# Moving one weight load behind the window load, and a set of small vector steps one place later, in a one-core decoder step

## What was changed

Two edits. On SP, the load of the z tile leaves its place between `win_k` and `slc_v` of round q, and stands, for the next round's tile, at the end of round q, behind `win_v` (its wait on `slot_used[3]` is the same one). On DVE, each small step of `cache_part` in rounds 5 to 7 moves one place later: step 0 from ahead of the wait for the cache pages to behind the first product, step 1 behind the first sum, step 2 behind the second product, step 3 behind the second sum and the wait that follows it.

```diff
                 load_window(q, 0, win_k, cache_full[2])
-                if q:
-                    load(3, 15 + q, I["w_in"][T_Z // 2 + q])
                 load_selected(1, 15 + q, q, slc_v)
                 sp.wait_ge(slot_used[2], 16 + q)
                 load_window(q, 1, win_v, cache_full[3])
+                if q < 3:
+                    load(3, 16 + q, I["w_in"][T_Z // 2 + q + 1])
...
             def cache_part(i, beside=lambda j: None):
 
-                beside(0)
                 dve.wait_ge(cache_full[3], 16 * PAGES * (i + 1))
...
                     def linked(ins):
                         link(ins)
-                        beside(2 * v + 1)
+                        beside(2 * v)
...
                     if v == 0:
                         link(ins)
-                        beside(2)
+                        beside(1)
                     else:
                         ins.then_inc(slot_used[3], 1)
                         dve.wait_ge(slot_used[3], i + 6)
+                        beside(3)
```

## What the kernel has to compute

```python
ada = c @ w_ada + b_ada                       # 6 vectors of 2048 for every sequence
h = rmsnorm(x) * (1 + sc1) + sh1
q, kv, nsa_gate, dn_qkv, dn_a, dn_b, dn_z, merge = split(h @ w_in)
q = rope(rmsnorm(q)); kc = rmsnorm(kc); ks = rope(rmsnorm(ks)); kw = rope(rmsnorm(kw))
# samples read 1024 past positions of a paged cache (8 pages each) and 512 of a window
ck = rope(compress(kc_all)); cv = compress(vc_all)     # 32 positions with weights, stride 16
p_cmp = softmax(q @ ck); imp = overlap(p_cmp)          # picks blocks of 64 positions
o = g0 * (p_cmp @ cv) + g1 * attend(selected blocks) + g2 * attend(window)
o_dn = gated_delta(conv(dn_qkv), ...) * silu(dn_z)
x = x + gt1 * ((g_nsa * (o @ w_br_a) + g_dn * (o_dn @ w_br_b)) @ w_out)
x = x + gt2 * peer(rmsnorm(x) * (1 + sc2) + sh2)       # experts, by far the longest part
```

## Where the time went without the edit

| | |
|---|---|
| median of 3 runs | 3127.99 us |
| the profiled execution's own time | 3127.99 us |
| its span in the profile | 3125.1 us |
| mean granted TensorE clock, share of full speed | 0.956 |
| PE busy | 93% |
| DVE busy | 54% |
| ACT busy | 31% |
| stages around the change | 323 to 403 us, and 580 to 736 us |

### Profiler output for the unedited kernel

The page is one execution under the profiler, slowest core; times in us unless marked ns, Lnnn a source line. Parts: engine busy times, 40 slices in busy tenths (PEclk is TensorE's granted clock), DMA queues, the critical chain, the costliest instruction groups (busy, mean ns, idle before and its releaser), DMA issues.

```text
span 3125.1 us, 42601 instructions
## 1 busy us (share of the span) xinstructions
PE 2895.7 (93%) x16484; PEld 2440.7 (78%) x16484; DVE 1675.5 (54%) x2748; ACT 954.3 (31%) x1257; POOL 18.6 (1%) x21
## 2 busy tenths in 40 slices
PE   4799998887688899997999999999999999999999
PEld 2587786666586686997988888888888888888887
DVE  0345564415423200655359877777655666666665
ACT  1001012312120210333311355555433444444443
POOL 0000000000000000000000000000000000000000
PEclk8899998998796899998999999999999999999999
DMA  9677655464110667553434565656986888878884
GB/s 397 254 260 248 235 230 193 158 201 174 61 55 34 257 253 304 208 190 135 162 140 172 181 227 216 228 216 229 370 330 248 295 290 288 285 282 290 293 292 171
DMA packets 192810, 707.21 MB, mean 226 GB/s; under 512 B 21942, under 2 KB 137270, under 8 KB 156086
## 3 DMA queue, kind: packets, MB, share of 16 engines
q1 hardware_dynamic: 181030, 671.96, 58.6%
q0 software_dynamic: 2304, 16.78, 1.4%
q10 hardware_dynamic: 9360, 16.85, 1.4%
HBM read 662.82 MB, written 51.09 MB: 228 GB/s over the span
## 4 chain that ended last, share of the span: by engine, by line
PE 87%; DVE 5%; DMA 4%; SPq 2%; ACT 1%; issue 1%; DVEq 0%; ACTq 0%
PE psum L572 16%; PE psum L1098 12%; PE psum L1148 7%; PE psum L1147 7%; PE psum L1149 7%; PE psum L1099 6%; PE psum L1057 5%; PE psum L973 3%; PE psum L974 3%; PE psum L975 3%; DMA ring<-in_w_ada 3%; PE psum L551 2%; PE psum L1078 2%; PE psum L738 1%; PE psum L790 1%
## 5 line engine op out<-in xcount | busy, mean ns | idle before, releaser
L2113 DVE TENSOR_TENSOR w_lo<-ring,w_hi 128x1024 fp32r<-128x1024 f32 x464 | 545.3, 1220 | 196.7 <-ACT w_hi L1519 196.4
L1098 PE MATMUL psum<-h_both,w_hi 128*128 128x512 f32 x1664 | 593.1, 399 | 1.2 <-DVE h_both L2129 1.2
L572 PE MATMUL psum<-hT,ring 128*128 128x264 f32 x2304 | 535.9, 394 | 10.7 <-DVE xT L1907 5.5
L572 PEld LDWEIGHTS psum<-hT,ring 128*128 128x128 f32 x2304 | 443.7, 194 | 98.5 <-issue 16.2
L1099 PE MATMUL psum<-h_both,w_lo 128*128 128x256 f32 x1664 | 466.0, 280 | 0.0
L1519 ACT ACTIVATE w_hi<-ring 128x1024 fp32r<-128x1024 f32 x464 | 451.9, 1045 | 32.8 <-ACT CK L1506 25.6
L1147 PE MATMUL psum<-w_hi,acts 128*128 128x512 f32 x1024 | 398.5, 389 | 0.0
L1149 PE MATMUL psum<-w_hi,acts 128*128 128x512 f32 x1024 | 398.4, 389 | 0.0
L1148 PE MATMUL psum<-w_lo,acts 128*128 128x512 f32 x1024 | 398.3, 389 | 0.0
L1098 PEld LDWEIGHTS psum<-h_both,w_hi 128*128 128x128 f32 x1664 | 312.7, 188 | 79.4 <-issue 7.9
L1099 PEld LDWEIGHTS psum<-h_both,w_lo 128*128 128x128 f32 x1664 | 313.1, 188 | 0.0
(11 more groups left out here) (424 smaller groups left out, 3632.5 us busy)
## 6 DMA issues: line engine op xcount, KB each, us to landing
ring<-in_w_peer_u SPq DMA_DIRECT2D x64, 2048.0 KB, 8.2
ring<-in_w_peer_v SPq DMA_DIRECT2D x64, 2048.0 KB, 7.8
ring<-in_w_ada SPq DMA_DIRECT2D x48, 2048.0 KB, 11.5
ring<-in_w_in SPq DMA_DIRECT2D x42, 2048.0 KB, 7.8
arena<-gelu_scratch SPq DMA_DIRECT2D x64, 512.0 KB, 8.5
arena<-route_w SPq DMA_DIRECT2D x64, 512.0 KB, 9.4
ring<-in_cache_cmp SPq DMA_DIRECT2D x64, 256.0 KB, 4.1
ring<-in_cache_slc SPq DMA_DIRECT2D x128, 128.0 KB, 2.2
```

The source lines that it names most:

```text
L572: mm = pe.matmul(bank[b + j][:, 0:NT], w[:, k, j * P:(j + 1) * P], hT[:, k, :], start=(k == 0), stop=(k == KT - 1))
L1098: pe.matmul(out, top[:, k, c], h2_both[:, :, k, 0:SEQ], start=k == 0, stop=False)
L2113: dve.tensor_tensor(w_lo[:, s, cols], ring[:, s, cols], w_hi[:, s % 2, cols], ALU.subtract).then_inc(S["expert_lo"], 1)
```

## Timing with the edit

The kernel now needs 3.2% more time.

The changed kernel takes 3227.36 us, the median of 4 runs (3224.64 to 3233.72), beside 3131.6 us for the kernel before in the runs of the same measurement (3126.42 to 3136.46). The ratio is 1.0316, 95% interval 1.03 to 1.0331: 3.2% slower, by the ratio some 99 us (94 to 104). The forecast was 3219 us with a range of 3203 to 3231.

A forecast was written before the change was run, and what follows sets the result against it. PE, busy 93% of the span, was taken to bound the kernel and to be on the path in both stages. The DVE edit's 22.7 us and the SP edit's 68.8 gave 91.5 on 3127.99, so 3219 us, range 3203 to 3231.

The forecast's parts named there:

- Edit A: DVE's small steps, rounds 6 and 7 of the first stage: later steps make PE wait, 22.7 us (19 to 26).
- The stops: First stage, near 344 and 395 us: PE's broadcast waits for DVE's head pair, about 12 us twice.
- The slow start: First stage: PE's matmuls run slower just after a new stop, 3.3 us.
- Edit B: z tile on SP, rounds 1 to 3 of the samples: blocked loads delay PE's scores, 68.8 us (58 to 75).
- a gap from the z load to the scores: Samples, each of rounds 1 to 3: from the end of z_part to the next scores, 18.3 + 5.6 = 23.9 us.
- a round's work from scores to the end of `z_part`: Samples, rounds 1 to 3: PE starts at the low clock after each wait, so 38.9 us each, not 35.5.
- SP's wait: Samples: SP stands at the z load until z_part frees slot 3, three times 26 to 27 us, 79 in all.
- rival 4: Samples: the rounds run at the high clock despite the waits, 3209 us; 17 in 100.
- The other rule: Samples: issue time is small next to transfer, so a gap would be 21.2 us and the sum 8 us lower.
- nothing that waits for a fixed time lies between, so their costs add: Between the two edited stages, 180 us apart: the two costs simply add, 22.7 + 68.8 = 91.5 us.
- Rival 1: Samples: the z load's new place frees SP's path from win_k to slc_v, so faster, 3115 us; 2 in 100.
- Rivals 2 and 3: 2: only the SP edit costs, 3197 us, 4 in 100; 3: only the DVE edit costs, 3151 us, 2 in 100.

The follow-up runs named there:

- step0_late: Against the kernel before, only DVE's step 0 moved behind the first product, SP and steps 1 to 3 as before; ratio 1.008 (1.0059 to 1.0101).
- sp_only: The kernel before with only the change's edit of SP (z tile behind win_v), DVE untouched; ratio 1.022 (1.019 to 1.025).
- z_pool: Against the kernel before, z tiles of rounds 1 to 3 issued by POOL when z_part frees slot 3, DVE as before; ratio 0.9988 (0.9968 to 1.0007).
- sp_one: Against the kernel before, only the z tile of round 1 moved behind win_v of round 0; ratio 1.0103 (1.0074 to 1.0132).
- dve_only: The kernel before with only the change's edit of DVE, SP untouched; ratio 1.0105 (1.0077 to 1.0133).
- before: The kernel before the change, unchanged, in its first profile; the profiled execution took 3127.99 us.

## Afterwards

### Why the prediction was right, and where it was off

**What bounds the kernel** held: both stages have PE on the path, and what the two stages lost was still lost at the end. Of the stages behind them, the one up to the attention of the prompt took 117.6 us in both kernels and the rest behind the samples 2389.5 against 2389.8.

**Edit A** was forecast at 22.7 us and measured 23.1 in the profiles. The stops were forecast at 12 us twice, measured 12.54 and 11.70. From the load of slot 2 to the product I took 15.1 us; it was 392.13 - 377.20 = 14.9. The slow start was forecast at 3.3 us behind each stop and is (2.12 + 10.03) - (1.15 + 7.39) = 3.6. That step 0 is the cause and the other steps cost nothing beside it is shown by `step0_late`. What I had not seen is how loose the yardstick is: with the old order L596 to L613 took 101.6, 102.0, 97.0, 100.4, 98.8 and 101.9 us in the six profiles, so against their mean, 100.3, edit A is 24.4. That the forecast and the first pair of profiles differ by only 0.4 us is therefore in part luck.

**Edit B** was forecast at 68.8 us; rounds 1 to 3 lost 71.0 in the changed kernel and 68.7 in `sp_only`. Its parts: a gap from the z load to the scores of 23.9 us, measured 671.76 - 648.05 = 23.7, 24.2 and 25.0; a round's work from scores to the end of `z_part` of 38.9 us, measured 38.4, 39.6 and 39.7. SP's wait was forecast at 79 us in three and is 86.1: the first is 34.1 in place of 27, since round 0 came late behind the slow attention of the prompt, while SP had its own work of round 0 done in time. The values never waited for `win_v`. The causes are shown: `z_pool` takes the blocking away and keeps the transfer, `sp_one` blocks once.

**That PE starts each round slow** held, but its place was half wrong. Windows of the changed kernel at the first scores of rounds 1 and 2 (length, busy, ..., granted clock, DMA share, GB/s):

```profile
671.70:675.20 3.50, 3.44 (x14) 1.45 (x17) 0.00 (x0) 0.00 (x0) 0.00 (x0) 0.59 0.53 151
734.30:737.80 3.50, 3.48 (x10) 1.32 (x12) 0.00 (x0) 0.00 (x0) 0.00 (x0) 0.50 0.53 154
```

A clock of 0.50 is 1.2 GHz; 0.59 is a stretch that was mostly at this level. So rival 4 (full clock, 3209 us) is out. The rule that the prediction took from the Trainium skill (TensorE: Matmul & The Clock Gate, HAM oscillation — how this bites in real kernels), that groups of matmuls behind a wait for a DMA start at the low clock, agrees with these rows.

But the prediction put all of the 3.4 us between a round of 38.9 and one of 35.5 down to the wait for the window. PE stops a second time in each round, 2.58 us for DVE's softmax ahead of the first piece of `z_part`. These are the 12 matmuls behind that stop in rounds 1, 2 and 3 of the kernel before, then in round 1 of the changed one:

```profile
625.31 2.91 PE L738 MATMUL psum<-hT,ring 128*128 128x264 f32 x12 [2.58 <-DVE smS L1835]
...
668.79 4.59 PE L738 MATMUL psum<-hT,ring 128*128 128x264 f32 x12 [2.58 <-DVE smS L1835]
...
706.95 4.41 PE L738 MATMUL psum<-hT,ring 128*128 128x264 f32 x12 [2.58 <-DVE smS L1835]
```

```profile
681.55 4.51 PE L738 MATMUL psum<-hT,ring 128*128 128x264 f32 x12 [2.58 <-DVE smS L1835]
```

In round 2 of the kernel before, the scores took 7.60 us in place of 5.85 and these 12 matmuls 4.59 in place of 2.91: half of the 3.4 us falls behind the second stop. Round 3 came out of no wait for the window and was slow there all the same (36.9 us of work). In the changed kernel both are slow in all three rounds, the scores with 7.21, 8.31 and 8.45 us, the 12 matmuls with 4.51, 4.60 and 4.49, so the term of 38.9 had the right size with half of its cause missing. Why the clock is low behind this second stop in some rounds and not in others, no run here shows.

The other rule of the Trainium skill (DMA: Bandwidth & Descriptors, Issuing engines are not separate DMA queues), by the prediction's estimate a gap of 21.2 us, does not decide the gap here: the issue of the 16 page DMAs took 16.71 us again, and the gaps were 23.7 to 25.0. For one DMA at a time the rule does agree: a page takes SP 17.19 / 16 = 1.07 us with the reading of its number, and lands 2.2 us after its issue. It is the sum of 16 in one queue that is longer than the 7.8 us of the same 2 MB in one DMA.

**The step that missed** is "nothing that waits for a fixed time lies between, so their costs add", taken to mean that the stage between stays as it is. It took 74.7 us in place of 68.1. These 6.7 us, the 1.9 us before round 5 and the 2.2 us that B came out higher are 10.8 of the 11.3 us by which the 102.8 us of span exceed the 91.5 us of the sum. The 1.9 us are within the spread: the three profiles of the kernel before reach that place at 291.9 to 294.6 us, and `z_pool`, the same program up to there, at 297.5, later than the changed kernel's 295.0. The runs, too, put the loss above the sum: their 94 to 104 us do not hold 91.5. The time of 3227.36 us lies even within the bounds before they were widened, 3205 to 3229, since those left room in A (up to 26) and B (up to 75), not because a longer stage between was foreseen.

**Rival 1 (faster)** fell, as expected, but its size was also wrong. It had SP's delay at the z load, 8.7 us, as something to win. `z_pool` took that delay away and won 4.8 us, since `slc_v` of round 1 needs slot 1, which the values of round 0 free only 2 us before `z_part` frees slot 3; SP waited there in its place, and PE still stopped 2.28 us ahead of round 2. Rivals 2 and 3 (one edit costs nothing) fell with `dve_only` and `sp_only`.

### What to carry to other kernels

Before an instruction is moved behind a wait in an in-order queue, look up in the trace when that wait ends and what stands behind it: the cost is the time until then, less the time at which the next needed thing would have been issued anyway, plus the slow start of PE. The same holds for small steps of a chain between two engines: put them ahead of a long wait as long as they are done before it ends; here step 1 moved ahead of the wait gave 9 us, where step 0 moved behind it cost 23. A load whose slot comes free late belongs on a queue with nothing else to do, or behind the loads whose slots are free already.

### What the runs showed of the hardware that was not expected

The same stretch of the same instructions ran in 68 or in 75 us, with PE's granted clock at 0.87 or 0.80, in kernels whose program up to there is equal (`before`, `sp_only`). PE works there in short bursts between DVE and ACT. With two profiles that differ by 7 us in an untouched stage, a difference of a few microseconds between kernels is read piece by piece, between like instructions, and not from the span.
